# RWKV scan levels: who copies X of the second lane, and where in its queue

## Time and profile before

| what | value |
|---|---|
| time, median of 3 runs (lowest to highest) | 3646.86 us (3644.57 to 3650.76) |
| profiled execution: time / span | 3648.11 / 3646.3 us |
| busy share of the span: PE, DVE, ACT, POOL | 86%, 41%, 24%, 8% |
| windows 1152 to 1660 us, the scan (508 us): PE, DVE, ACT, POOL busy | 419.4, 265.0, 193.9, 136.7 us |
| X copies on ACT (L2106), both lanes | 64 of 585 ns |
| Y additions on DVE (L2249) | 80 of 691 ns |

### The profile page before, as it was taken

One profiled execution on the slowest core, in us unless ns is written; L12 is line 12 of the kernel. 1 busy time (PEld: TensorE's weight loads), 2 busy tenths in 40 slices (PEclk: granted clock), 3 DMA queues, 4 the chain that ended last, 5 costly groups with the idle time before them and its releaser, 6 DMA issues. The chain is left out here.

```text
span 3646.3 us, 95140 instructions
## 1 busy us (share of the span) xinstructions
PE 3121.2 (86%) x42406; PEld 2257.6 (62%) x42406; DVE 1479.6 (41%) x2409; ACT 889.9 (24%) x1501; POOL 290.6 (8%) x241
## 2 busy tenths in 40 slices
PE   6978879997877888787897956676999999999996
PEld 3855558886565666674786945533566666666663
DVE  3355653333663554546565885524111111111111
ACT  2114322222222343331343532301000011100000
POOL 0020200000311132230000013100000000000000
PEclk7989789999898999997998967887999999999998
DMA  7252332222133100103653520221999999999993
GB/s 285 82 172 81 133 139 93 93 93 93 45 142 124 50 21 29 42 4 124 231 185 119 196 82 3 100 98 38 399 408 407 405 405 406 406 406 408 406 405 148
DMA packets 220725, 684.12 MB, mean 188 GB/s; under 512 B 26096, under 2 KB 51184, under 8 KB 187712
## 3 DMA queue, kind: packets, MB, share of 16 engines
q1 hardware_dynamic: 190288, 647.72, 46.4%
q10 hardware_dynamic: 30192, 32.77, 2.6%
HBM read 659.46 MB, written 20.97 MB: 187 GB/s over the span
## 5 line engine op out<-in xcount | busy, mean ns | idle before, releaser
L3466 PE MATMUL experts_psum_gu<-ring,experts_x 128*32 128x256 f32 x9216 | 507.6, 381 | 13.8 <-ACT experts_x L3510 13.8
L3466 PEld LDWEIGHTS experts_psum_gu<-ring,experts_x 128*32 128x32 f32 x9216 | 296.8, 111 | 216.2 <-ACT experts_x L3510 15.4
L3570 DVE TENSOR_TENSOR experts_gate<-experts_psum_gu,experts_bias 128x768 f32<-128x768 f32 x32 | 30.6, 957 | 863.9 <-PE experts_psum_gu L3466 863.9
L3489 PE MATMUL experts_psum_down<-experts_weights,experts_hiddenT 128*32 128x256 f32 x6144 | 339.1, 381 | 4.2 <-ACT experts_hiddenT L3518 4.2
L3489 PEld LDWEIGHTS experts_psum_down<-experts_weights,experts_hiddenT 128*32 128x32 f32 x6144 | 200.6, 111 | 136.8 <-issue 6.0
L818 PE MATMUL mlp_psum_bank<-mlp_x_high,mlp_w_high 128*128 128x512 f32 (+1 forms) x512 | 175.6, 343 | 12.6 <-DVE xT_rounded L322 12.6
L296 DVE TENSOR_TENSOR ring_rounded<-ring,mlp_w_high 128x1024 fp32r<-128x1024 f32 x128 | 156.7, 1226 | 50.6 <-ACT mlp_w_high L291 50.5
L3514 ACT ACTIVATE experts_sigmoid<-experts_gate 128x768 f32<-128x768 f32 x32 | 27.0, 843 | 615.3 <-DVE experts_gate L3572 615.3
L818 PE MATMUL mlp_psum_bank<-xT_rounded,mlp_w_high 128*128 128x512 f32 (+1 forms) x512 | 173.8, 339 | 0.0
L818 PE MATMUL mlp_psum_bank<-mlp_x_high,ring_rounded 128*128 128x512 f32 (+1 forms) x512 | 173.2, 338 | 0.0
L3466 PE MATMUL experts_psum_gu<-xT,experts_x 128*32 128x256 f32 x3072 | 171.6, 379 | 0.0
(11 more groups left out here) (724 smaller groups left out, 5796.5 us busy)
## 6 DMA issues: line engine op xcount, KB each, us to landing
ring<-in_w_gu SPq DMA_DIRECT2D x186, 1024.0 KB, 18.0
experts_weights<-in_w_down SPq DMA_DIRECT2D x128, 1024.0 KB, 19.4
ring<-in_ada_w SPq DMA_DIRECT2D x36, 2048.0 KB, 8.7
ring<-in_mlp_w SPq DMA_DIRECT2D x32, 2048.0 KB, 8.0
xT<-in_w_gu SPq DMA_DIRECT2D x64, 1024.0 KB, 18.9
ring<-in_w_in SPq DMA_DIRECT2D x12, 2048.0 KB, 7.6
ring<-in_ab_w_in SPq DMA_DIRECT2D x6, 2048.0 KB, 9.7
ring<-in_w_rkv SPq DMA_DIRECT2D x6, 2048.0 KB, 8.5
```

Source lines behind the costliest of these rows:

```text
L3466: mm = nc.tensor.matmul(pg[o, q, gr, :], x, w[:, c:c + C], start=(u == 0 and gr != 1), stop=(u == U - 1), skip_group_check=True)
L3489: mm = nc.tensor.matmul(pd[o, gr, :], hidT[:, ch, gr, GROUP * v:GROUP * v + GROUP], w[:, ch, C * c:C * c + C], start=(v == 0 and ch == 0 a ...
L3570: v.tensor_tensor(gt[:, :, :], pg[:, 0, 0:GROUPS, :], rep(bias[:, 0, :], GROUPS), ALU.add).then_inc(s_bg, 1)
```

```diff
@@ block.scalar
                         if k < HALF_LEVELS - 1:
-                            for l in range(2):
-                                copy(X[l][:, :, :], banks[l][:, 2, :], s_xr[l], s_xc[l])
+                            copy(X[0][:, :, :], banks[0][:, 2, :], s_xr[0], s_xc[0])
@@ block.vector
                                 v.tensor_copy(pair(Y[l][:, :, :]), banks[l][:, 0:2, 256:512]).then_inc(s_yc[l], 1)
+                        if 0 < k < HALF_LEVELS - 1:
+                            take(s_xr[1])
+                            v.tensor_copy(X[1][:, :, :], heads(banks[1][:, 2, :])).then_inc(s_xc[1], 1)
                         if nxt:
                             if k == 1:
                                 mix_k(i + 1)
```

## The result

| | time, median (lowest to highest) |
|---|---|
| before, 5 runs | 3644.57 us (3637.14 to 3650.76) |
| after, 5 runs | 3667.81 us (3660.19 to 3670.12) |
| ratio | 1.0068, 95% interval 1.0055 to 1.0081: slower by 24.8 us (20 to 30 us) |

The profiled execution took 3660.19 us with a span of 3658.4 us. Its span is only 12.1 us longer than the one before, because the stages around the scan happened to be shorter in it: the scan's first lane-1 copy of Y starts at 1151.70 us instead of 1158.82, and what follows the last step's is 5.7 us shorter. From there to the same copy of the last step, seven steps of the scan took 480.8 us instead of 455.8 us, 25.0 us more, which is the whole of the timed difference.

What follows compares the result with a forecast made beforehand. No engine was taken as full in the scan's inverse levels; VectorE's order behind each copy counts. 4 x 2.1 + 3 x 0.3 - 0.8 = 8.5 us, taken as 8, gave 3654.8 us, range 3648 to 3661.

Steps and rivals of the forecast that it cites:

- the one in level 1: Level 1 of the scan: mix_k starts 1.75 us later behind X, Y addition slips as much, next T products about 0.6 us.
- TensorE's wait for the chunk decay: Level 2: with the X copy gone from ScalarE, TensorE's 1.25 us wait shrinks; 1.2 us back, 0.6 net of level 1.
- The next step's subtractions on VectorE: Level 3: a copy in front of them delays exp_a, with T's copies behind it, by 0.3 us, or 1.2 behind bonus.
- the scaling on VectorE in level 4: Level 4: the copy in front of the scaling costs 1.0 us more, with the solve already waiting 0.51 us for VectorE.
- A delay ahead of a context step: Scan step ahead of a context step: loses about 0.3 us, as 1 us of VectorE's idle time absorbs the rest.
- one ahead of a latent step: Scan step ahead of a latent step: loses 1.2 + 1.0 - 0.1 = 2.1 us.
- The term of -0.1 us: Part of the sum for a step ahead of a latent step: takes 0.1 us off its loss, no source given.
- The last step gains 0.8 us: Last step of the scan: gains some 0.8 us, taken off the summed loss.
- The strongest case for the other side: Seven steps: earlier decay frees TensorE by 1.25 us, VectorE's idle time swallows delays; 3639 us; faster by over 0.2%: 0.08.

## Why the prediction was wrong

The main cause of the 24.8 us is the place of the copy in VectorE's queue: in front of the preparation of the scan's next step, and while the copy waits for X, that preparation and all VectorE work behind it wait too. With the same 32 copies on the same engine behind that preparation, the kernel took 3646.46 us against 3643.70 us before (ratio 1.0010, interval 0.9998 to 1.0021), and the inverse levels of the seven steps that have a successor took 239.9 us, against 239.4 before and 270.8 with the change.

The forecast was slower by 8 us, to 3654.8 us, with a range up to 3661. The direction was right; the time was 3667.8 us, three times the forecast difference. The step that failed first is the one in level 1: it carried the late start of mix_k (the three VectorE operations that prepare the next step's k) on to the Y addition unchanged, with the durations of the old trace. Step by step:

- **VectorE waits for X ahead of mix_k and starts it 1.75 us late; the next Y addition slips as much, and the next T products by 0.6 us.** The start was right: VectorE waited 1.07 us and began 1.76 us later in the step examined, the second of the eight. The slip behind it failed. The sum kept mix_k's durations from the trace before. Moved, mix_k begins just behind GpSimd's mask product, and its operations took 2.28, 2.18 and 1.23 us instead of 1.22, 1.23 and 2.17. The addition slipped by 2.84 us and the T products by 1.8 us. The time from level 1 to 2 (from lane 1's Y addition in one level to that in the next) became 17.9 us longer over seven steps. mix_k itself took 10.3 us more in them, and 7.6 us are left for the wait and the copy. With that mask product cut to an eighth, and all else as in the change, mix_k's operations came down to 1.33, 1.23 and 1.23 us and level 1 to 2 by 13.3 us, with a stretch that the kernel before had too; the timed ratio, 1.0054 (1.0036 to 1.0072), is not clear of the 1.0068 of the full change. VectorE made to wait for X there with no copy moved also stretched mix_k, to 1.23, 2.17 and 2.18 us.
- **What the forecast didn't have: why mix_k stretches.** In the changed kernel mix_k's first operation starts 0.07 us behind GpSimd's product and takes 1.06 us longer. The Trainium skill, "SBUF — State Buffer", section "SBUF: two separate sides", says that a VectorE operation with two SBUF inputs and a GpSimd operation that reads SBUF take a shared port pair for a whole instruction, and the one that comes second is blocked. The trace agrees: with VectorE only made to wait for X, mix_k's first operation came ahead of GpSimd's (at 1229.59 us, GpSimd's at 1230.13) and took 1.23 us.
- **TensorE's wait for the chunk decay pays back 1.2 us, 0.6 us net of level 1.** The mechanism was right, the net was not. In the step examined TensorE's next T products came 1.8 us late and the products that used to wait for the decay 0.6 us late, so 1.2 us did come back, out of a delay three times the forecast one. The wait of 7.2 us in all is gone. From level 1 to 3 the change costs 14.8 us over seven steps (17.9 less 3.1). With VectorE's wait for X alone, no copy moved, the delay fitted into the decay's wait, and the time didn't change (ratio 1.0001, interval 0.9987 to 1.0014).
- **The next step's subtractions on VectorE, with ScalarE's exp_a and T's copies behind them, slip in level 3, the scaling on VectorE in level 4.** Right in kind. TensorE's waits for T's copies grew from 10.7 to 18.6 us, and in front of the solve it waited 2.44 us in the step examined, instead of 0.51. exp_a started 3.1 us later in that step and the scaling 6.1 us. With the copies moved in levels 2 to 4 alone, the levels took 16.3 us more.
- **Left out: TensorE's clock.** The sum took every matmul at the speed of the trace before. In the step examined the granted clock stood at 0.50 (1.2 GHz) in a wait of 2.62 us and behind it, and 32 products took 1.13 us instead of 0.70, 30 more 1.81 instead of 1.04. Before the change, and with the copies behind the preparation, the granted clock was 1.00 in every level of the seven steps; with the change each step had a level with 0.63 to 0.85. Keeping TensorE busy in its waits held the clock at 1.00 in the levels and brought level 3 to 4 from 52.0 to 47.0 us, of an excess of 11.3 us. The Trainium skill, "TensorE: Matmul & The Clock Gate", section "What's actually happening", calls the throttled state the default, which activity releases; the runs with fillers agree with that.
- **A delay ahead of a context step costs 0.3 us and one ahead of a latent step 2.1 us.** Mis-sized. From one step's copy of Y to the next, the steps ahead of a latent one (1, 2, 5 and 6) lost 5.7, 3.3, 5.9 and 4.0 us, 18.9 us where the sum had 8.4; those ahead of a context one (0, 3 and 4) lost 0.7, 1.6 and 3.7 us, 6.0 us where the sum had 0.9. The term of -0.1 us in the 2.1 us was read from no row. VectorE's bonus products, queued only ahead of latent steps, are stretched as well: the first took 2.19 us in the step examined instead of 1.22.
- **The last step gains 0.8 us.** It lost 0.2 us: its Y addition of level 5 came 0.2 us later behind the first copy of Y.

The strongest case for the other side, an earlier decay that outweighs absorbed delays and gives 8 us, didn't hold. Part of it is real: with the copies behind the preparation level 2 to 3 shrank by 4.7 us, but levels 1 to 2 and 4 to 5 grew by 2.1 and 3.8 us.

What stays open: how the excess in levels 3 to 5 divides between the delays and the clock outside level 3 to 4, and why the time from level 5 to the next step fell by 6.5 us. The idle time of TensorE that the profile puts down to issue fell by 5.9 us in it (30.7 to 24.8), and by 5.3 us in the levels (7.8 to 2.5), which goes with it but was not tested.

## What to carry to other kernels

Before an operation is put into an engine's queue, look at what stands behind it and what other engines are doing at that moment: an operation that waits for its input holds back all work behind it, and here 0.69 us of copy became 2.84 us at the next addition. A duration from the trace holds only at its place: here a VectorE operation on 128x1024 f32 with two SBUF inputs took 2.2 to 2.3 us when it began behind a GpSimd product of 128x512, and 1.2 us with none in its way. Where an input isn't there yet, let work that is ready go first: the same copies behind the preparation cost nothing that could be measured.

## What was not expected of the hardware

- Behind TensorE's longer waits the granted clock fell: over the seven steps it was 0.93 to 0.98, and 0.97 to 1.00 before. The matmuls behind the waits took up to 1.7 times as long (1.81 against 1.04 us).
- Fillers that keep TensorE busy held the clock and won nothing: with short ones the kernel was 25.7 us slower than before, with long ones 44 us, and TensorE's issue time was larger. A 64x64 filler instruction took 32 ns (62 in 1.98 us), one of the level's T products 18 ns (62 in 1.10 us). The fillers write their outputs to the partitions of their inputs, and so do the kernel's own products with v, which took 32 ns too (62 in 1.97 us); the T products partly write to the other half. Whether this is the reason was not tried.
- A single profiled execution hides half of the difference: spans differ by 12.1 us, medians by 23.2 us, and only the scan taken by itself (25.0 us) agrees with the ratio.
